# A decoder layer on 8 cores: own columns of x copied on the chip, and the ada matrix laid out and loaded in pairs of chunks

## The chip, the cores and the metric

The kernel runs as one program on the 8 cores of one Trainium2 chip. Each core has TensorE (PE), VectorE (DVE), ScalarE (ACT), GpSimd (POOL) and SyncE (SP), its own on-chip memory, and 16 DMA engines. The metric is device time in microseconds of the slowest core. Core n computes 64 of the 512 tokens and reads what it needs of the others itself; the cores exchange nothing.

## The reference

One decoder layer, batch 1, 512 tokens, width 1024, all in float32. Cut to what is computed:

```python
ada = silu(c) @ w_ada + b_ada                       # 1024 -> 6 * 1024
sh1, sc1, g1, sh2, sc2, g2 = split(ada, 6)
h = rmsnorm(x, norm1_g) * (1 + sc1) + sh1
z = h @ w_in + b_in
hm = mlstm(conv and silu of q, k; v; gates)         # 4 heads of 128
ha = dsa(q, k, v; the 128 best keys of each query)  # 8 heads of 64
y = concat(headnorm(hm) * sigmoid(mo), headnorm(ha)) @ w_out
x = x + g1 * y
h2 = rmsnorm(x, norm2_g) * (1 + sc2) + sh2
q = h2 @ w_peer_q                                   # 8 heads of product keys
e, gate = the 16 best of 128 * 128 experts per head and token
x = x + g2 * sum(gate * gelu(h2 . u[e]) * v[e])
return rmsnorm(x, final_g)
```

## The kernel before

Each engine has its own program, written out by hand in order, and engines wait for one another on semaphores. Nearly all loads are issued by SP on one queue, in the order of the code, each after a wait for its buffer. The expert rows are fetched by POOL with indirect DMAs on a second queue.

Channels lie on the 128 partitions: x is 8 tiles `kb` of 128 channels by 512 tokens, the own 64 tokens being the last columns (`OWN0:`). The stages:

- **Start, to about 24 us.** x is loaded in four DMAs (semaphores `xq_in0` to `xq_in3`), squared and summed.
- **Input projection, to about 120 us.** The matrix `w_ada` comes in blocks of 128x1024 (512 KB). The 24 chunks of sh1, sc1 and g1 are reduced on DVE against silu(c) (`ada_sum`); SP loads them with `ada_load` into nine slots, between the weights `wa_raw`, `wqo_raw` and `wv_raw`. Nineteen of them (0 to 18) are issued ahead of the third `wv_raw`. For each tile kb DVE scales x, ACT makes `hs_hi`, `h_own` and `wa_hi`, DVE makes the low parts, PE multiplies. DVE then looks for the best keys.
- **Mixing, to about 160 us.** The 16 blocks of sc2 and sh2 (`ada_block(0)` to `ada_block(15)`) are multiplied on PE (`ada_product`, L1438), in the order 4 to 15, then 0 to 3; each block ends with a step of the semaphore `ada_mm`. SP loads blocks 4 to 7 into `ada_side`, 8 to 13 as three pairs into `ada_wide` (after `v_done`), 14 and 15 into `ada_side` again (after `ada_mm` 1 and 2), and 0 to 3 into `ada_raw` (each after a step of `ada_used`).
- **Own columns.** After `w_out`, DVE adds the product to the own columns of x. They have a buffer of their own, `x_own`, loaded a second time from memory by SP (L457) after the query weights of the first pair, the keys, and a wait for `k_ready`, since its buffer lies where the conv taps were. Behind it on the queue stand the query weights `wq` of pairs 1 to 3 and `wg`, the four loads of the g2 part of `w_ada`.
- **Experts, from about 170 us.** DVE picks the experts of a pair of heads (`route`). For each of 64 slots POOL fetches 128 rows of 8 KB (one per partition, L551) into a ring of 12 buffers; the first gather is issued when the first expert is known (`first`), the second when eight are (`eight`). DVE takes the dot products, ACT gelu and gate, PE adds the second halves into `y_bank`.

Of the kernel before, what the change touches and what calls it, by code (L numbers as in the profile page):

```python
# [16 lines left out]
D = 1024  # L17
T = 512
P = 128
KB = D // P  # L20
# [48 lines left out]
def ada_round(n):  # L69

    before = ada_slot(n)[1]
    return 1 if before is None else ada_round(before) + 1
# [30 lines left out]
def build_layer(nc, x_in, cols_in, rows_in, ada_in, w_a, w_qo, w_v, g2_in, wout_in, wq_in, keys_in, experts, out):  # L103
# [4 lines left out]
    def at(name, shape, offset, dt=fp32):  # L108
        size = 4
        for n in shape[1:]:  # L110
            size *= n
        assert BASE + offset + size <= 229344, (name, offset, size)
        return nc.alloc_sbuf_tensor_at(name, shape, dt, offset=BASE + offset)
# [6 lines left out]
    ada_raw = at("ada_raw", [P, ADA_RING, D], 50176)  # L120
    rows = at("rows", [4, 4, T], 0)
    taps = at("taps", [P, 2, CONV_W, T], 10240)
    x_own = at("x_own", [P, KB, OWN], 8192)
    zmisc = at("zmisc", [P, T], 8192)
    decay = at("decay", [P, NT, M_HEADS, OWN], 10240)
    sdec = at("sdec", [P, NT, M_HEADS, OWN], 14336)
# [20 lines left out]
    wqo_raw = at("wqo_raw", [P, WQO_SLOTS, WQO], A3)  # L147
    wv_raw = at("wv_raw", [P, WV_SLOTS, T], A3 + 12288)
    wv_lo = at("wv_lo", [P, WV_SLOTS, T], A3 + 18432, fp32r)
    qtap = at("qtap", [P, CONV_W, M_HEADS, OWN], A3)  # L150
    prob_t = at("prob_t", [P, 2, NT, P], A3 + 4096)
    num = at("num", [OWN, M_HEADS, M_DH + 1], A3 + 12288)
# [132 lines left out]
    with ctx:  # L285
# [18 lines left out]
        def ada_chunk(n):  # L304
            slot = ada_slot(n)[0]
            return ada_raw[:, slot, :] if slot < ADA_RING else ada_early[:, slot - ADA_RING, :]
# [9 lines left out]


        def block_sem(m):
            if m < ADA_RING + SIDE_SLOTS:
                return f"ada_in{m}"  # L320
            wide = m - ADA_RING - SIDE_SLOTS
            return f"ada_in{ADA_SLOTS - 1 + wide // 2}" if wide < WIDE_SLOTS else block_sem(ADA_RING + wide - WIDE_SLOTS)

        def block_round(m):
            if m < ADA_RING + SIDE_SLOTS:
                return ada_round({0: 20, 1: 21, 2: 22, 3: 23, 4: 18, 5: 19, 6: 15, 7: 16}[m]) + 1
            wide = m - ADA_RING - SIDE_SLOTS
            if wide >= WIDE_SLOTS:
                return block_round(ADA_RING + wide - WIDE_SLOTS) + 1
            return ada_round(17) + 1 if wide < 2 else 1  # L330
# [13 lines left out]
        @block.sync  # L344
        def _(sp):
            for k in range(4):
                sp.dma_start(x[:, 2 * k:2 * k + 2, :], x_in[:, 2 * k:2 * k + 2, :]).then_inc(S(f"xq_in{k}"), 16)

            def ada_load(n):

                slot, before = ada_slot(n)
                if before is not None:
                    sp.wait_ge(S("ada_used"), before + 1)
                sp.dma_start(ada_chunk(n), ada_in[n]).then_inc(S(f"ada_in{slot}"), 16)

            def block_load(m):

                sp.dma_start(ada_block(m), ada_in[ADA_DVE + m]).then_inc(S(block_sem(m)), 16)

            def block_pair(m):  # L360

                wide = m - ADA_RING - SIDE_SLOTS
                sp.dma_start(ada_wide[:, wide:wide + 2, :], ada_in[ADA_DVE + m:ADA_DVE + m + 2].rearrange("n p d -> p n d")
                             ).then_inc(S(block_sem(m)), 16)

            def wa_load(kb):
                if kb >= WA_SLOTS:
                    sp.wait_ge(S("a_done"), kb - WA_SLOTS + 1)
                sp.dma_start(wa_raw[:, kb % WA_SLOTS, :], w_a[kb]).then_inc(S(f"wa_in{kb % WA_SLOTS}"), 16)

            def wqo_load(kb):
                if kb >= WQO_SLOTS:
                    sp.wait_ge(S("qo_done"), kb - WQO_SLOTS + 1)
                sp.dma_start(wqo_raw[:, kb % WQO_SLOTS, :], w_qo[kb]).then_inc(S(f"wqo_in{kb % WQO_SLOTS}"), 16)

            def wv_load(kb):
                if kb >= WV_SLOTS:

                    sp.wait_ge(S("wv_low"), kb - WV_SLOTS + 1)
                sp.dma_start(wv_raw[:, kb % WV_SLOTS, :], w_v[kb]).then_inc(S(f"wv_in{kb % WV_SLOTS}"), 16)  # L380

            def wout_load(k):

                if k == 0:
                    sp.wait_ge(S("h_low"), KB)
                    sp.wait_ge(S("h_own"), KB)
                    sp.wait_ge(S("ada_used"), ADA_G1 + 4)
                sp.dma_start(wout[:, 2 * k:2 * k + 2, :], wout_in[:, 2 * k:2 * k + 2, :]).then_inc(S("wout_in"), 16)


            for n in range(2):
                ada_load(n)
            wa_load(0)
            ada_load(2)
            ada_load(3)
            wa_load(1)
            for n in range(4, 8):
                ada_load(n)
            wa_load(2)
            for n in range(8, 11):  # L400
                ada_load(n)
            wa_load(3)
            ada_load(11)
            ada_load(12)
            wa_load(4)
            ada_load(13)
            ada_load(14)
            wa_load(5)
            ada_load(15)
            wa_load(6)  # L410
            wa_load(7)
            ada_load(16)
            ada_load(17)
            wv_load(0)
            wqo_load(0)
            wv_load(1)
            ada_load(18)
            wv_load(2)
            wqo_load(1)
            ada_load(19)  # L420
            wqo_load(2)
            for n in range(20, 23):
                ada_load(n)
            wv_load(3)
            wqo_load(3)
            wv_load(4)
            wqo_load(4)
            wqo_load(5)
            wout_load(0)
            wv_load(5)  # L430
            wout_load(1)
            wqo_load(6)
            ada_load(23)
            wv_load(6)
            wqo_load(7)
            wv_load(7)
            wout_load(2)
            wout_load(3)
            for m in range(4, 8):
                block_load(m)  # L440

            sp.wait_ge(S("v_done"), NT)
            block_pair(8)
            block_pair(10)
            block_pair(12)
            for m in (14, 15):
                sp.wait_ge(S("ada_mm"), m - 13)
                block_load(m)
            for m in range(4):
                sp.wait_ge(S("ada_used"), ADA_G1 + 5 + m)  # L450
                block_load(m)
            sp.dma_start(wq[:, 0, :, :], wq_in[0]).then_inc(S("xq_in0"), 16)
            for side in range(2):
                sp.dma_start(keys[64 * side:64 * side + 64, :, :], keys_in[side]).then_inc(S("keys_in"), 16)

            sp.wait_ge(S("k_ready"), M_HEADS)
            sp.dma_start(x_own[:, :, :], x_in[:, :, OWN0:]).then_inc(S("x_own_in"), 16)  # L457
            for p in range(1, PAIRS):
                sp.wait_ge(S("ada_mm"), SIDE_SLOTS + 2 * p)
                sp.dma_start(wq[:, p, :, :], wq_in[p]).then_inc(S(f"xq_in{p}"), 16)  # L460

            def wg2_load(k):
                sp.dma_start(wg2[:, 2 * k:2 * k + 2, :], g2_in[:, 2 * k:2 * k + 2, :]).then_inc(S("end_in"), 16)


            sp.wait_ge(S("proj_done"), 1)
            wg2_load(0)
            wg2_load(1)
            sp.wait_ge(S("proj_done"), 3)
            wg2_load(2)  # L470
            wg2_load(3)

            sp.dma_start(row_end[:, :], rows_in[:, R_G2:R_END]).then_inc(S("end_in"), 16)
            sp.wait_ge(S("out_ready"), 1)
            sp.dma_start(out, y_end[:, :]).then_inc(S("out_saved"), 16)
            sp.wait_ge(S("out_saved"), 16)
# [89 lines left out]
        def _(act):  # L566
# [34 lines left out]
            for kb in range(KB):  # L601
                act.wait_ge(S("h_scaled"), kb + 1)
                A(hs_hi[:, kb, :], scaled[:, kb % 2, :], ACT.Identity, bias=sh1[:, kb:kb + 1]).then_inc(S("h_high"), 1)  # L603
                A(h_own[:, kb, :], scaled[:, kb % 2, WIN0:], ACT.Identity, bias=sh1[:, kb:kb + 1]
                  ).then_inc(S("h_own"), 1)
                wa_high(kb)

            def idx_relu(p):
                act.wait_ge(S("idx_dot"), p + 1)
# [188 lines left out]
        def _(dve):  # L798
# [261 lines left out]
            def ada_column(dst, v, c):  # L1060
# [9 lines left out]
            own.did(V.tensor_copy(x2_amp[:, :, OWN], sh2[:, :]))  # L1070
            own.do(V.scalar_tensor_tensor(out=amp2[:, :], in0=amp2[:, :], scalar=1.0, in1=cols[:, C_N2:C_N2 + KB],
                                          op0=ALU.add, op1=ALU.mult))
            dve.wait_ge(S("x_own_in"), 16)
            for k, c in enumerate(quarters):
                dve.wait_ge(S("proj_done"), k + 2)
                V.tensor_copy(proj[:, c], proj_bank[k][:, 0:D // 4]).then_inc(S("proj_out"), 1)
# [553 lines left out]
def lay_out(inputs):  # L1630
# [11 lines left out]
    def by_head(m):  # L1642
# [25 lines left out]
    shared = {  # L1668
        "cols": cols,
        "ada": np.concatenate([np.stack([blocks[n] for kb in range(KB) for n in (KB + kb, kb)]), blocks[2 * KB:3 * KB],  # L1670
                               w_ada[:, 4 * D:5 * D].reshape(KB, P, D), w_ada[:, 3 * D:4 * D].reshape(KB, P, D)]),
        "w_a": first(w_in).reshape(KB, P, WA),
        "w_qo": np.concatenate([w_in[:, mq], w_in[:, mo]], axis=1).reshape(KB, P, WQO),
        "w_v": w_in[:, mv].reshape(KB, P, T),
# [33 lines left out]
```

## Time and profile before

| | us |
|---|---|
| median of 3 timed runs (lowest, highest) | 388.18 (386.75, 388.86) |
| the profiled execution, as timed | 384.36 |
| its span on core 5, the slowest | 382.6 |
| shortest span of a core (core 0) | 374.5 |

The profile page is of core 5. A busy engine is one with an instruction running. The DMA share is the mean busy share of the core's 16 DMA engines, and GB/s is what they moved. The chain that ended last is followed back from the last instruction to what released it. Of the span, PE is busy 73%, DVE 62%, ACT 38% and POOL 27%; the core reads 117 MB, 67 of them expert rows.

### The profile page before, as it was taken

The numbers are of one execution on the slowest core, as the hardware profiler recorded it, in microseconds if no ns is written. First come the engines' busy times: TensorE is split into PE (matmuls) and PEld (weight loads), VectorE is DVE, ScalarE is ACT, GpSimd is POOL, SyncE is SP. The second block draws the span as 40 slices with busy tenths as digits, with TensorE's granted clock in tenths as the row PEclk, the third lists the DMA queues.
The fourth block names the chain that finished last, engine by engine and source line by source line (L and its number), as shares of the span: only waits on it lengthen the run. The fifth ranks groups of instructions, "written<-read, shape, count | busy, mean of one in ns | idle before, by whom it ended". The sixth has DMA issues, their size and how long they took to land.

```text
span 382.6 us, 4533 instructions; the slowest of 8 cores (374.5 to 382.6 us)
## 1 busy us (share of the span) xinstructions
PE 280.8 (73%) x1531; PEld 171.3 (45%) x1531; DVE 238.7 (62%) x559; ACT 146.9 (38%) x370; POOL 104.8 (27%) x104
## 2 busy tenths in 40 slices
PE   6798989999897999999616676547755174666664
PEld 1655656577676576688404233224222142222222
DVE  2679988399989573478597443783436943443352
ACT  1533233669645261113625232343233332222233
POOL 2000000063745000016732632217432073241000
PEclk9999999999998599999975869859975586555556
DMA  7999979969995699999999999999999999999990
GB/s 188 304 347 335 336 278 289 324 223 300 328 341 183 212 259 262 368 355 296 334 337 348 340 348 339 337 343 317 333 344 341 338 344 344 341 323 344 323 337 33
DMA packets 22491, 117.82 MB, mean 308 GB/s; under 512 B 3522, under 2 KB 3522, under 8 KB 12994
## 3 DMA queue, kind: packets, MB, share of 16 engines
q0 software_dynamic: 9504, 67.11, 51.4%
q1 hardware_dynamic: 12818, 50.35, 41.3%
q8 instruction: 12, 0.20, 0.2%
q14 instruction: 11, 0.09, 0.1%
q10 hardware_dynamic: 146, 0.07, 0.1%
HBM read 117.26 MB, written 0.26 MB: 307 GB/s over the span
## 4 chain that ended last, share of the span: by engine, by line
DMA 41%; DVE 23%; PE 22%; issue 5%; ACT 3%; POOL 2%; SPq 1%; POOLq 0%; DVEq 0%; ACTq 0%
DMA ring<-in_experts,expert 18%; DMA ring<-in_experts,half_row 8%; DMA ring_more<-in_experts,expert 8%; PE bank L1591 5%; DMA wv_raw<-in_w_v 3%; DMA wa_raw<-in_w_a 3%; DVE score L934 2%; DVE best L932 2%; DMA x<-in_x 2%; PE bank L1424 2%; PE bank L1408 2%; PE bank L1438 1%; PE bank L1238 1%; POOL ring L551 1%; PE bank L1383 1%
## 5 line engine op out<-in xcount | busy, mean ns | idle before, releaser
L1591 PE MATMUL bank<-ring,diag 128*64 128x256 f32 x352 | 67.1, 517 | 52.3 <-ACT diag L788 52.0
L1194 DVE CUSTOM_DVE_ANT_0 dot_junk<-ring,h_tok 128x1024 f32<-128x1024 f32 x44 | 53.3, 1224 | 56.6 <-DMA ring<-in_experts,expert 55.3
L551 POOL DMA_INDIRECT ring<-in_experts,expert x42 | 48.2, 1149 | 106.1 <-PE bank L1591 55.4
L1591 PEld LDWEIGHTS bank<-ring,diag 128*64 128x64 f32 x352 | 34.3, 180 | 87.9 <-issue 85.2
L1591 PE MATMUL bank<-ring_more,diag 128*64 128x256 f32 x160 | 33.5, 547 | 28.4 <-ACT diag L788 28.3
L784 ACT ACTIVATE gelu<-dots 128x1 f32<-128x1 f32 x64 | 12.8, 201 | 92.1 <-DVE dots L1194 92.1
L1194 DVE CUSTOM_DVE_ANT_0 dot_junk<-ring_more,h_tok 128x1024 f32<-128x1024 f32 x20 | 24.3, 1224 | 27.7 <-DMA ring_more<-in_experts,expert 27.4
L1591 PEld LDWEIGHTS bank<-ring_more,diag 128*64 128x64 f32 x160 | 16.1, 189 | 45.9 <-issue 44.7
L551 POOL DMA_INDIRECT ring_more<-in_experts,expert x20 | 23.3, 1165 | 32.9 <-PE bank L1591 31.3
L788 ACT ACTIVATE diag<-half_sum,coef 128x64 f32<-128x64 f32 x64 | 22.3, 348 | 9.0 <-PE bank L1591 7.0
L526 POOL TENSOR_TENSOR wv_lo<-wv_raw,wv_hi 128x512 fp32r<-128x512 f32 x3 | 4.7, 1607 | 74.4 <-DVE score L908 74.4
L1225 PE MATMUL bank<-hs_hi,wa_hi 128*128 128x512 f32 x48 | 19.9, 415 | 2.8 <-DVE wa_lo L876 2.8
L785 ACT ACTIVATE coef<-gelu,gate 128x1 f32<-128x1 f32 x64 | 18.8, 294 | 2.1
L504 POOL TENSOR_TENSOR taps<-taps 128x511 f32<-128x511 f32 (+2 forms) x12 | 16.0, 1336 | 10.7 <-ACT taps L622 10.1
L1227 PE MATMUL bank<-hs_lo,wa_hi 128*128 128x512 f32 x48 | 18.8, 391 | 0.0
L1226 PE MATMUL bank<-hs_hi,wa_lo 128*128 128x512 f32 x48 | 18.7, 390 | 0.0
L1614 PE MATMUL bank<-wg,silu_rep 128*64 128x512 f32 x32 | 18.6, 679 | 0.0
L1225 PEld LDWEIGHTS bank<-hs_hi,wa_hi 128*128 128x128 f32 x48 | 9.0, 187 | 12.5 <-issue 9.1
L814 DVE CUSTOM_DVE_ANT_0 ada_raw<-ada_raw,silu_bc 128x1024 f32<-128x1024 f32 x12 | 14.4, 1220 | 0.2 <-DVE rstd L808 0.2
L814 DVE CUSTOM_DVE_ANT_0 ada_early<-ada_early,silu_bc 128x1024 f32<-128x1024 f32 x12 | 14.3, 1219 | 0.0
L1225 PE MATMUL bank<-wv_hi,hs_hi 128*128 128x512 f32 x32 | 13.4, 418 | 0.4 <-DVE wv_lo L941 0.4
L603 ACT ACTIVATE hs_hi<-scaled,sh 128x512 fp32r<-128x512 f32 x8 | 5.8, 725 | 19.9 <-DVE scaled L865 19.9
(291 smaller groups left out, 517.9 us busy)
## 6 DMA issues: line engine op xcount, KB each, us to landing
ada_raw<-in_ada SPq DMA_DIRECT2D x16, 512.0 KB, 13.3
wa_raw<-in_w_a SPq DMA_DIRECT2D x8, 896.0 KB, 10.6
ada_early<-in_ada SPq DMA_DIRECT2D x12, 512.0 KB, 13.7
wqo_raw<-in_w_qo SPq DMA_DIRECT2D x8, 512.0 KB, 10.1
wout<-in_wout SPq DMA_DIRECT2D x4, 1024.0 KB, 12.5
wq<-in_wq SPq DMA_DIRECT2D x4, 1024.0 KB, 12.0
wg<-in_g SPq DMA_DIRECT2D x4, 1024.0 KB
ada_side<-in_ada SPq DMA_DIRECT2D x6, 512.0 KB, 15.0
```

The costliest lines, as they stand in the source:

```text
L504: ins = pool.tensor_tensor(acc, acc, taps[:, c % 2, back, 0:T - back], ALU.add)
L551: pool.indirect_dma_start(out=ring_slot(n), out_offset=None, in_=experts, in_offset=bass.IndirectOffsetOnAxis(ap=expert[:, pair, k:k + 1], ...
L784: own.do(A(gelu[:, n:n + 1], dots[:, n:n + 1], ACT.Gelu))
L785: own.do(A(coef[:, n:n + 1], gelu[:, n:n + 1], ACT.Copy, scale=gate[:, pair, k:k + 1]))
L788: A(diag[:, n % 2, :], half_sum[:, 0:OWN], ACT.Copy, scale=coef[:, n:n + 1]).then_inc(S("diag"), 1)
L814: V.tensor_tensor_reduce(out=chunk, in0=chunk, in1=silu_bc[:, :], scale=1.0, scalar=0.0, op0=ALU.mult, op1=ALU.add, accum_out=ada_acc[:, n ...
L1194: V.tensor_tensor_reduce(out=dot_junk[:, n % 2, :], in0=ring_slot(n)[:, 0:D], in1=h2_tok[:, :], scale=1.0, scalar=0.0, op0=ALU.mult, op1=A ...
L1225: mm(dst, a_hi, b_hi, start=start, stop=False, skip_group_check=True)
L1226: mm(dst, a_lo, b_hi, start=False, stop=False, skip_group_check=True)
L1227: return mm(dst, a_hi, b_lo, start=False, stop=stop, skip_group_check=True)
L1591: ins = mm(y_bank[k][below(half), 0:D // 4], diag[:, n % 2, :], v[:, c], start=(n == 0), stop=(n == SLOTS - 1))
L1614: ins = mm(end_bank[0][below(k), :], silu_rep[:, kb, :], wg2[:, kb, c], start=(kb == 0), stop=False)
```

## The change

1. `x_own` is no longer loaded. ACT copies the own columns out of x in the loop over kb, after the third `wa_hi`, into a buffer that nothing else uses; DVE waits for that copy.
2. In memory the ada matrix now lies in pairs of chunks: row p of chunk 2k is followed by row p of chunk 2k+1, 8 KB together. A single chunk is then 128 pieces of 4 KB that begin 8 KB apart (before: one run of 512 KB, read as 128 pieces of 4 KB).
3. Blocks 4 to 15 are loaded as six pairs in pieces of 8 KB. Before, blocks 8 to 13 came in pairs in pieces of 4 KB, and 4 to 7, 14 and 15 singly. Blocks 14 and 15 now wait together for the second step of `ada_mm`. Blocks 0 to 3 and the 24 chunks for DVE still come singly.

```diff
-    x_own = at("x_own", [P, KB, OWN], 8192)
+    x_own = at("x_own", [P, KB, OWN], A3 + 24576)
         def block_sem(m):
+            if m < ADA_RING:
+                return f"ada_in{m}"
             if m < ADA_RING + SIDE_SLOTS:
-                return f"ada_in{m}"
+                return f"ada_in{m // 2 * 2}"
...
-                sp.dma_start(ada_chunk(n), ada_in[n]).then_inc(S(f"ada_in{slot}"), 16)
+                sp.dma_start(ada_chunk(n), ada_in[n // 2, :, n % 2, :]).then_inc(S(f"ada_in{slot}"), 16)
             def block_load(m):
-                sp.dma_start(ada_block(m), ada_in[ADA_DVE + m]).then_inc(S(block_sem(m)), 16)
+                n = ADA_DVE + m
+                sp.dma_start(ada_block(m), ada_in[n // 2, :, n % 2, :]).then_inc(S(block_sem(m)), 16)
             def block_pair(m):
-                wide = m - ADA_RING - SIDE_SLOTS
-                sp.dma_start(ada_wide[:, wide:wide + 2, :], ada_in[ADA_DVE + m:ADA_DVE + m + 2].rearrange("n p d -> p n d")
-                             ).then_inc(S(block_sem(m)), 16)
+                if ADA_RING + SIDE_SLOTS <= m < ADA_RING + SIDE_SLOTS + WIDE_SLOTS:
+                    slot, home = m - ADA_RING - SIDE_SLOTS, ada_wide
+                else:
+                    slot, home = m - ADA_RING if m < KB else 0, ada_side
+                sp.dma_start(home[:, slot:slot + 2, :], ada_in[(ADA_DVE + m) // 2]).then_inc(S(block_sem(m)), 16)
...
-            for m in range(4, 8):
-                block_load(m)
+            block_pair(4)
+            block_pair(6)
             sp.wait_ge(S("v_done"), NT)
             block_pair(8)
             block_pair(10)
             block_pair(12)
-            for m in (14, 15):
-                sp.wait_ge(S("ada_mm"), m - 13)
-                block_load(m)
+            sp.wait_ge(S("ada_mm"), 2)
+            block_pair(14)
...
-            sp.wait_ge(S("k_ready"), M_HEADS)
-            sp.dma_start(x_own[:, :, :], x_in[:, :, OWN0:]).then_inc(S("x_own_in"), 16)
...
                 wa_high(kb)
+                if kb == 2:
+                    act.wait_ge(S("xq_in2"), 16)
+                    A(x_own[:, :, :], x[:, :, OWN0:], ACT.Copy).then_inc(S("x_own"), 1)
...
-            dve.wait_ge(S("x_own_in"), 16)
+            dve.wait_ge(S("x_own"), 1)
...
-                               w_ada[:, 4 * D:5 * D].reshape(KB, P, D), w_ada[:, 3 * D:4 * D].reshape(KB, P, D)]),
+                               w_ada[:, 4 * D:5 * D].reshape(KB, P, D), w_ada[:, 3 * D:4 * D].reshape(KB, P, D)])
+            .reshape(-1, 2, P, D).transpose(0, 2, 1, 3),
```

On SP's queue, from the blocks of the mixing stage to the loads of g2, this stands before; `wg_73` is `wg2`, and `x2`, `x3`, `x4` at the end count loads in a row:

```order
L358 DMA ada_side<-in_ada 128x1024 x4
L363 DMA ada_wide<-in_ada 128x2x1024 x3
L358 DMA ada_side<-in_ada 128x1024 x2
L358 DMA ada_raw<-in_ada 128x1024 x4
L452 DMA wq<-in_wq 128x2048
L454 DMA keys<-in_keys 64x1024 x2
L457 DMA x_own<-in_x 128x8x64
L460 DMA wq<-in_wq 128x2048 x3
L463 DMA wg_73<-in_g 128x2048 x4
```

And this after:

```order
L369 DMA ada_side<-in_ada 128x2048 x2
L369 DMA ada_wide<-in_ada 128x2048 x3
L369 DMA ada_side<-in_ada 128x2048
L361 DMA ada_raw<-in_ada 128x1024 x4
L456 DMA wq<-in_wq 128x2048
L458 DMA keys<-in_keys 64x1024 x2
L462 DMA wq<-in_wq 128x2048 x3
L465 DMA wg_72<-in_g 128x2048 x4
```

The load of x_own is gone from between the keys and `wq`; the six single blocks of `ada_side` have become three pairs, and a pair is one row of 2048 elements per partition where it was two of 1024.

On ACT, in the loop over the tiles kb of the input projection (the third and fourth turn), this stands after:

```order
L605 ACTIVATE hs_hi<-scaled,sh_139 128x512
L606 ACTIVATE h_own<-scaled,sh_139 128x68
L592 ACTIVATE wa_hi<-wa_raw 128x768
L611 ACTIVATE x_own<-x 128x512
L605 ACTIVATE hs_hi<-scaled,sh_139 128x512
L606 ACTIVATE h_own<-scaled,sh_139 128x68
L592 ACTIVATE wa_hi<-wa_raw 128x768
```

The row of x_own is new; before, the fourth `hs_hi` followed the third `wa_hi` directly.

## Rows read from the trace of the kernel before

**Rows 1.** The page's head, of the slowest core.

```profile
span 382.6 us, 4533 instructions; the slowest of 8 cores (374.5 to 382.6 us)
```

**Rows 2.** The page's part 4: shares of the chain by line.

```profile
DMA ring<-in_experts,expert 18%; DMA ring<-in_experts,half_row 8%; DMA ring_more<-in_experts,expert 8%; PE bank L1591 5%; DMA wv_raw<-in_w_v 3%; DMA wa_raw<-in_w_a 3%; DVE score L934 2%; DVE best L932 2%; DMA x<-in_x 2%; PE bank L1424 2%; PE bank L1408 2%; PE bank L1438 1%; PE bank L1238 1%; POOL ring L551 1%; PE bank L1383 1%
```

**Rows 3.** Stretches, core 5: length, busy of five engines; clock, DMA share, GB/s last.

```profile
2.00:11.00 9.00, 5.78 (x6) 1.66 (x6) 2.66 (x4) 2.85 (x4) 1.22 (x6) 1.00 0.96 231
22.00:28.00 6.00, 5.26 (x19) 3.24 (x19) 4.67 (x8) 1.99 (x4) 0.00 (x0) 1.00 1.00 342
104.00:109.00 5.00, 5.00 (x28) 3.89 (x27) 4.78 (x7) 2.18 (x4) 3.11 (x3) 1.00 0.99 309
112.00:116.00 4.00, 3.56 (x14) 2.11 (x14) 3.25 (x8) 2.52 (x6) 1.02 (x2) 1.00 0.93 380
120.00:130.00 10.00, 9.33 (x36) 7.55 (x36) 5.91 (x13) 5.61 (x10) 0.54 (x2) 0.56 0.97 307
...
154.00:160.00 6.00, 6.00 (x52) 3.54 (x48) 1.32 (x8) 0.00 (x0) 0.00 (x0) 1.00 1.02 392
...
200.00:360.00 160.00, 95.44 (x464) 46.13 (x464) 85.11 (x200) 52.57 (x172) 57.58 (x49) 0.68 0.99 338
```

**Rows 4.** The chain in order of time: start, us, what.

```profile
59.87 13.06 DMA wv_raw<-in_w_v
...
177.12 13.91 DMA ring<-in_experts,expert
```

**Rows 5.** POOL in order of time, core 5: start, us; idle before, releaser.

```profile
170.01 1.12 POOL L551 DMA_INDIRECT ring<-in_experts,expert  x1 [44.29 <-DVE expert L1170]
173.49 0.95 POOL L551 DMA_INDIRECT ring<-in_experts,expert  x1 [2.35 <-DVEq L1177]
```

**Rows 6.** SP in order of time, core 5: start, us, issues.

```profile
98.66 2.47 SPq L358 DMA_DIRECT2D ada_side<-in_ada  x4
...
132.00 1.19 SPq L358 DMA_DIRECT2D ada_side<-in_ada  x2
133.24 7.50 SPq L358 DMA_DIRECT2D ada_raw<-in_ada  x4
...
142.69 0.60 SPq L457 DMA_DIRECT2D x_own<-in_x  x1
```

**Rows 7.** DMA packets of core 5 in 150 to 154 us.

```profile
DMA packets 1155, 0.98 MB, mean 245 GB/s; under 512 B 1047, under 2 KB 1047, under 8 KB 1087
```

**Rows 8.** Queues, core 5, in 172:174, then 174:176: packets, MB, share (q0 gathers, q1 loads).

```profile
q0 software_dynamic: 33, 0.27, 51.3%
q1 hardware_dynamic: 57, 0.34, 43.4%
...
q0 software_dynamic: 74, 0.61, 97.1%
```

**Rows 9.** Core 6: span, POOL's first issues; loads in 168:170; DMA tenths in 172:174.

```profile
core 6 of [0, 1, 2, 3, 4, 5, 6, 7], span 380.3 us
...
166.87 1.12 POOL L551 DMA_INDIRECT ring<-in_experts,expert  x1 [43.31 <-DVE expert L1170]
170.35 0.95 POOL L551 DMA_INDIRECT ring<-in_experts,expert  x1 [2.35 <-DVEq L1177]
...
q1 hardware_dynamic: 3, 0.00, 0.1%
...
DMA  0400300000000699909990099000090954300000
```

**Rows 10.** ACT in order of time, core 5: the third wa_hi and what follows.

```profile
34.83 0.83 ACT L590 ACTIVATE wa_hi<-wa_raw 128x768 fp32r<-128x768 f32 x1
38.82 0.72 ACT L603 ACTIVATE hs_hi<-scaled,sh 128x512 fp32r<-128x512 f32 x1 [3.15 <-DVE scaled L865]
```

**Rows 11.** PE in order of time, core 5: the products with the ada blocks.

```profile
130.85 3.64 PE L1438 MATMUL bank<-ada_side,silu_c 128*32 128x256 f32 x32
...
143.52 2.80 PE L1438 MATMUL bank<-ada_wide,silu_c 128*32 128x256 f32 x48
```

More of the change, by code:

```diff
@@ L325, in block_round @@
             if m < ADA_RING + SIDE_SLOTS:
-                return ada_round({0: 20, 1: 21, 2: 22, 3: 23, 4: 18, 5: 19, 6: 15, 7: 16}[m]) + 1
+                return ada_round({0: 20, 1: 21, 2: 22, 3: 23, 4: 18, 5: 18, 6: 15, 7: 15}[m]) + 1
             wide = m - ADA_RING - SIDE_SLOTS
```

## The prediction

> **What bounds the kernel now.** I read the page's head first, then the chain that ended last by line, then the table of stretches, and only then single transfers. The profiled execution took 384.36 us, of which 382.6 us are the span of the slowest core, core 5 [rows 1], and 1.8 us lie around it. It stands 3.8 us (1.0%) under the median of the three timed runs, 388.18 us, whose spread is 386.75 to 388.86. I work each term out in us on core 5's span and take the sum off the median unscaled, since 1% of a term of one or two us is nothing.
>
> The chain by line [rows 2] gives 34% of the span to gathers of expert rows and only 8% to earlier loads. The stretch 200 to 360 us shows why: the DMA share is 0.99 at 338 GB/s [rows 3]. From the first gather on, the kernel waits for one thing, the moving of 67 MB of expert rows. So the last stretch ends when its bytes are through, and it can be made shorter only by starting the unbroken stream earlier.
>
> What sets that start? In order of time the chain has a DMA step at 59.87 us (wv_raw, 13.06 us), and then none until the gathers [rows 4]. Between 73 and 170 us it runs over DVE, PE and ACT. The first gather is issued at 170.01 us, the second only at 173.49 us, because POOL waits for the second piece of routing [rows 5]. The first wait is put down to DVE, not to a transfer.
>
> **x_own, the load that goes.** It is one DMA, issued at 142.69 us [rows 6], of 1024 pieces of 256 bytes: 64 columns of four bytes for each of 8 tiles in each of 128 partitions. The stretch 150 to 154 us shows them, 1047 of its 1155 packets being under 512 bytes [rows 7]. That stretch moves 0.98 MB, of which 0.26 MB are x_own. The other 0.72 MB would take 1.8 us at the 392 GB/s of the next stretch, or 2.1 us at the 338 GB/s of the gathers [rows 3]. So x_own holds the engines for 1.9 to 2.2 us; I take 2.0. If its bytes alone counted it would be 0.26 MB / 392 GB/s = 0.7 us, the lower bound.
>
> Nobody waits for x_own itself, since the chain has no DMA step here [rows 4]. What its removal does is let wq and wg behind it on the queue end earlier by 2.0 us. Before, these still compete with the first gather: in 172 to 174 us the load queue moves 57 packets and the gather queue 33, and in 174 to 176 us the gather queue has the engines alone with 74 [rows 8]. A gather is 128 packets of 8 KB, one per partition. By 176 us 107 are through, and the other 21 at 37 per us take until 176.6. Then the second gather starts, with no hole.
>
> Take 2.0 us of loads away and the first gather would be through at 174.6 at the earliest, but the second is issued at 173.49 whatever the loads do. Core 6 shows what happens then, because its loads are through when its gathers start (3 load packets in 168 to 170 us): its second gather is issued at 170.35 us, and in the 40 slices of 172 to 174 us packets set in again at the 14th, 172.65 us [rows 9]. That is 2.3 us from issue to data. On core 5 the second gather can thus not move data before 173.49 + 2.3 = 175.8 us. **The gain is 176.6 - 175.8 = 0.8 us, not 2.0.** The rest becomes a hole in front of the second gather. After that POOL needs about 1 us for each further issue [rows 5], less than the engines need to move one (1.05 MB at 338 GB/s is 3.1 us), so no third hole follows. Bounds: 0, if the second gather's data come a little later than core 6's; 2.0, if it comes early enough or the routing moves too.
>
> **x_own, the copy that comes.** One ACT copy of 128x512 stands behind the third wa_hi. A row of that size, hs_hi, takes 0.72 us. ACT ends that wa_hi at 34.83 + 0.83 = 35.66 us and starts its next work at 38.82 us after 3.15 us idle, waiting for DVE [rows 10]. The copy and its wait (for x, which has been there since the squares) fit in. Cost 0; without that cover, 0.7 us, since the next hs_hi feeds the chain. Its new place overlaps nothing that lives then, so it no longer waits for the keys.
>
> **Blocks 4 to 15 in pairs.** Blocks 8 to 13 are used from 143.52 us, 14 and 15 right after them, blocks 4 to 7 from 130.85 us [rows 11]. Blocks 4 to 7 have been on the queue since 98.66 us [rows 6], and the chain has no DMA step there [rows 4]. So any change of their speed is hidden; cost 0. Does a piece of 8 KB move faster at all? In 154 to 160 us, pieces of 8 KB run at 392 GB/s, in 112 to 116 us pieces of 4 KB at 380, and in 120 to 130 us again pieces of 4 KB at 307 [rows 3]. No: the spread within one size is larger than between the two.
>
> One of these edits adds a wait: blocks 14 and 15 now go together after the second product, where 14 went after the first. Four products take 3.64 us [rows 11], so half a MB starts 0.9 us later than the 132.00 us of before [rows 6]. Behind that wait on SP stand the four reloads of ada_raw, which waited for DVE until 133.24 anyway. It may push the loads back by up to 0.9 us and leaves 1.1 of the 2.0 us; since only 0.8 can be used, it costs 0.
>
> **The layout of all 24 chunks for DVE.** Each is still 128 pieces of 4 KB, but the pieces now lie 8 KB apart in memory, where they followed each other. The trace has no such transfer, and this one isn't hidden: the queue is served in order, 19 chunks (10 MB) stand ahead of the third wv_raw, and that one is on the chain [rows 4]. Bounds by the nearest rows: chunks 4 to 7 as they are run at 342 GB/s (22 to 28 us). wout, pieces of 8 KB that lie 32 KB apart, runs at 309 (104 to 109 us), x, pieces of 4 KB that lie 16 KB apart, at 231 (2 to 11 us, which holds the start of the program as well) [rows 3]. The 10 MB take 29.2 us at 342 and 32.4 at 309: a price between 0 and 3.2 us, and 14 us by x. I take 0, because the contiguous pairs of 120 to 130 us ran at 307, as slow as wout, so that rate goes with the moment and not with the pitch; and nothing in it argues for a gain.
>
> The page "DMA: Bandwidth & Descriptors" of the Trainium skill (section "Latency and other measured facts") speaks against the layout: copies whose rows lie 512 KiB apart reach 207 GB/s, and 103 to 164 at 2 to 8 MiB, where padding restores the rate. By its mildest figure the 10 MB would take 48 us, 19 us more, an estimate; the pitch here is 8 KB, far under the page's, and no run here shows it.
>
> **Sum.** -0.8 (gathers) + 0 (copy) + 0 (pairs) + 0 (layout) = -0.8 us; 388.18 - 0.8 = **387.4 us**.
>
> **The rivals.** (A) *All 2.0 us come through*: then 386.2 us. For it speaks that the engines are full from 154 us on, so less work should mean an earlier end. Against it speaks the hole of core 6 [rows 9]; that core's span, 380.3 us from a first gather at 166.87, is no shorter, counted from that gather, than core 5's (213.4 and 212.6 us) [rows 1, 5, 9]. (B) *Nothing comes through*, 388.2 us: a hole in the stream is made up further on. The same two numbers speak for it, 0.8 us apart though core 6 has the hole and core 5 has not; the share of 0.99 from 200 us on, which leaves no room for it, speaks against. (C) *The layout slows the early loads*: at wout's rate +3.2 - 0.8, thus 390.6 us. It passes half a per cent of a loss when 10 MB take 2.7 us longer, at 313 GB/s, 8% under today's 342. For it: x's row. Against it: the 307 GB/s of contiguous pairs. (D) *The edit doesn't do what it says*, since pieces of 8 KB are cut into smaller ones: the pairs are hidden either way, so the time is that of my forecast.
>
> **How the numbers follow.** The forecast with (D) 0.50, (A) 0.18, (B) 0.21, (C) 0.11. A measurement of this kernel tells about 0.5% (1.9 us) from no change, so the bounds are 386.2 and 390.1. (A) sits on the lower one: I count 0.10 of it as faster, and 0.11 of the others, for the runs' own spread of 1 us to either side. Of (C) 0.08 is slower, with 0.02 from the rest. Faster 0.21, same 0.69, slower 0.10. The range reaches from (A) less the spread, 385.0, to (C) short of its full price, 390.0; under 1 in 5 is left out.
>
> **What would show it.** In the new profile: x_own's packets under 512 bytes gone from 150 to 154 us, and the last load ending near 172 us on core 5; the first and second gather issued 3.5 us apart as now; a stretch with a DMA share well under 0.9 just ahead of the second gather on cores that had none; the ACT copy between two idle times with hs_hi unmoved; 22 to 28 us still at about 340 GB/s. The prediction is wrong if the first gather itself is issued more than 1 us earlier or later on most cores, or if the early stretches run under 315 GB/s.

## The result, and the profile after

The changed kernel takes **395.71 us** (median of 4 runs, 393.76 to 396.89) beside 387.69 us for the kernel before (4 runs, 386.75 to 388.86). The ratio is 1.0228, 95% interval 1.0175 to 1.0282: 2.3% slower, about 8 us. Forecast were 387.4 us, with 390.0 as the upper end. In some runs of any kernel one part of the cores is granted a lower clock and the time is longer: ratios here leave such runs out, and the medians in the table of experiments take them in.

The head of the changed kernel's page; the slowest core is core 3.

```profile
span 393.9 us, 4530 instructions; the slowest of 8 cores (384.5 to 393.9 us)
```

The span is 11.3 us longer than that of [rows 1], but the profiled execution of the kernel before was a quick one, 384.36 us beside a median of 387.69; the loss to be explained is the 8 us of the medians. The chain in order of time (start, us, what) has a longer step early on. First the kernel before, core 5:

```profile
37.77 10.38 DMA wa_raw<-in_w_a
```

and the changed kernel, core 3:

```profile
37.00 13.88 DMA wa_raw<-in_w_a
...
169.43 5.12 PE bank L1536 x24
...
179.44 1.12 POOL ring L553
...
182.91 0.94 POOL ring L553
```

The first gather is issued at 179.44 us, against 170.01 on the slowest core before [rows 5]; the two gathers stand 3.47 us apart, as they did. From the first gather to the end it is 214.5 us (393.9 - 179.44), against 212.6 before. So nearly all of the loss is there before the gathers start, and the stretch of 67 MB takes nearly what it took.

Where does it arise? The stretches of the kernel before, core 5 (length, busy of PE, PEld, DVE, ACT, POOL; clock, DMA share, GB/s last):

```profile
28.00:36.00 8.00, 6.85 (x31) 4.74 (x30) 7.93 (x15) 3.41 (x6) 0.00 (x0) 1.00 1.01 331
36.00:44.00 8.00, 8.00 (x34) 4.82 (x33) 7.58 (x17) 1.81 (x3) 0.00 (x0) 1.00 1.00 343
44.00:52.00 8.00, 7.24 (x32) 5.07 (x31) 6.26 (x13) 2.36 (x4) 0.00 (x0) 1.00 1.00 338
```

and of the changed kernel, core 3:

```profile
22.00:28.00 6.00, 5.64 (x18) 3.10 (x18) 5.44 (x10) 1.70 (x3) 0.00 (x0) 1.00 1.03 363
28.00:36.00 8.00, 6.87 (x30) 4.72 (x29) 7.93 (x17) 4.04 (x7) 0.00 (x0) 1.00 0.97 250
36.00:44.00 8.00, 7.37 (x31) 4.17 (x29) 6.05 (x11) 1.81 (x3) 0.00 (x0) 1.00 0.99 317
44.00:52.00 8.00, 5.40 (x22) 3.50 (x22) 4.35 (x10) 1.81 (x3) 0.00 (x0) 1.00 0.98 307
...
184.00:186.00 2.00, 2.00 (x22) 1.86 (x14) 1.83 (x8) 1.07 (x3) 1.61 (x2) 0.81 0.44 115
...
200.00:360.00 160.00, 101.02 (x476) 49.05 (x478) 89.30 (x232) 54.21 (x177) 60.78 (x54) 0.63 0.99 338
```

Between 28 and 52 us the engines are as busy as before (share 0.97 to 0.99) and move less: 250, 317 and 307 GB/s against 331, 343 and 338. Over these 24 us that is 7.0 MB against 8.1, or 3.3 us of transfer at 338: about half of what core 3 turns out to lose in the loading (below). Where the other half arises these stretches don't show. A busy DMA share therefore doesn't mean a full rate. On all eight cores the stretch 28 to 36 us fell, to 250 to 304 GB/s from 327 to 344. From 200 us on the rate is the same, 338 GB/s [rows 3].

One row of DVE that comes right behind the loading of the first matrices (zk), one later (decay) and the one that releases the first gather (expert), in order of time (start, us, what). Before, core 5, then core 3:

```profile
79.24 2.62 DVE L918 TENSOR_TENSOR zk<-zk,valid 128x28 f32<-128x28 f32 x4
...
122.19 1.22 DVE L977 TENSOR_TENSOR decay<-wcol,bank 128x1024 f32<-128x1024 f32 x1
...
169.57 0.15 DVE L1170 CAST expert<-expert_f 128x1 uint32<-128x1 f32 x1
...
75.90 2.29 DVE L918 TENSOR_TENSOR zk<-zk,valid 128x28 f32<-128x28 f32 x4 [0.24 <-ACT zk L638]
...
120.03 1.22 DVE L977 TENSOR_TENSOR decay<-wcol,bank 128x1024 f32<-128x1024 f32 x1
...
164.96 0.15 DVE L1170 CAST expert<-expert_f 128x1 uint32<-128x1 f32 x1
```

After, again core 5, then core 3:

```profile
84.27 2.37 DVE L923 TENSOR_TENSOR zk<-zk,valid 128x28 f32<-128x28 f32 x4 [0.17 <-ACT zk L643]
...
126.98 1.22 DVE L982 TENSOR_TENSOR decay<-wcol,bank 128x1024 f32<-128x1024 f32 x1
...
174.67 0.15 DVE L1175 CAST expert<-expert_f 128x1 uint32<-128x1 f32 x1
...
81.94 2.29 DVE L923 TENSOR_TENSOR zk<-zk,valid 128x28 f32<-128x28 f32 x4 [0.25 <-ACT zk L643]
...
126.08 1.22 DVE L982 TENSOR_TENSOR decay<-wcol,bank 128x1024 f32<-128x1024 f32 x1
...
179.00 0.15 DVE L1175 CAST expert<-expert_f 128x1 uint32<-128x1 f32 x1
```

On core 5 all three are later by the same 5 us (5.03, 4.79, 5.10). On core 3 the first two are later by 6.0 us, the third by 14.0. Over all eight cores these rows average 77.1 and 83.9 us (zk), 120.5 and 127.1 (decay), 166.3 and 174.8 (expert): +6.8, +6.6, +8.5. So **6.8 of the 8.5 us arise before zk**, in the loading, and are carried to the first gather unchanged. These are averages of one execution each; in the run with the layout alone, below, the three are 85.9, 129.7 and 175.2 us, so +8.8, +9.2 and +9.0, and there, on the average, no more is lost between zk and the first gather.

The other 1.7 come late and mostly on single cores: behind decay core 3 loses 8.0 us more, which is 1.0 of the average, and core 5 only 0.3. Two stretches of the changed kernel, core 3, and the second of them on core 5:

```profile
160.00:170.00 10.00, 9.82 (x68) 7.20 (x67) 3.97 (x17) 1.98 (x9) 0.00 (x0) 0.78 0.95 298
170.00:178.00 8.00, 8.00 (x37) 6.17 (x37) 3.53 (x10) 0.45 (x2) 0.00 (x0) 0.50 0.52 177
...
170.00:178.00 8.00, 7.34 (x63) 6.15 (x62) 6.72 (x34) 1.68 (x5) 1.12 (x1) 1.00 0.99 335
```

Core 3 is granted 0.50 (the 1.2 GHz level) there, core 5 1.00 (2.4 GHz), and the 24 products of L1536 in the chain above take 5.12 us. The same products in the chain of the kernel before, core 5, with a clock of 1.00 from 160 to 170 us:

```profile
163.60 2.68 PE bank L1531 x24
```

That core 3 fell to the lower level because its loads came late was not tried.

### The profile page after: what moved, and what is told of

Its sections match the earlier page's. It is cut to its first block, busy times and chain, and to the rows that moved or that the text cites. A ratio compares the mean times of both kernels' runs of the same rounds, so it can differ in the third digit from the quotient of the medians.

```text
span 393.9 us, 4530 instructions; the slowest of 8 cores (384.5 to 393.9 us)
## 1 busy us (share of the span) xinstructions
PE 298.7 (76%) x1531; PEld 182.6 (46%) x1531; DVE 240.1 (61%) x559; ACT 147.6 (37%) x371; POOL 102.2 (26%) x104
## 4 chain that ended last, share of the span: by engine, by line
DMA 38%; PE 26%; DVE 24%; issue 5%; ACT 4%; POOL 3%; POOLq 0%; DVEq 0%; SPq 0%; ACTq 0%
DMA ring<-in_experts,expert 17%; DMA ring<-in_experts,half_row 8%; DMA ring_more<-in_experts,expert 7%; PE bank L1596 4%; DMA wa_raw<-in_w_a 4%; DVE score L939 3%; DVE best L937 3%; PE bank L1230 2%; PE bank L1429 2%; PE bank L1231 2%; PE bank L1232 2%; DMA x<-in_x 2%; POOL ring L553 2%; PE bank L1536 2%; PE bank L1443 1%
## 5 line engine op out<-in xcount | busy, mean ns | idle before, releaser
L1596 PE MATMUL bank<-ring,diag 128*64 128x256 f32 x352 | 71.4, 546 | 43.5 <-ACT diag L793 42.3
L553 POOL DMA_INDIRECT ring<-in_experts,expert x42 | 46.3, 1102 | 114.4 <-PE bank L1596 57.6
L1596 PEld LDWEIGHTS bank<-ring,diag 128*64 128x64 f32 x352 | 36.3, 190 | 82.0 <-issue 78.1
L1596 PE MATMUL bank<-ring_more,diag 128*64 128x256 f32 x160 | 34.6, 564 | 28.2 <-ACT diag L793 28.2
L553 POOL DMA_INDIRECT ring_more<-in_experts,expert x20 | 22.4, 1119 | 34.1 <-PE bank L1596 32.0
L1619 PE MATMUL bank<-wg,silu_rep 128*64 128x512 f32 x32 | 21.0, 760 | 0.0
L1231 PE MATMUL bank<-hs_hi,wa_lo 128*128 128x512 f32 x48 | 19.5, 406 | 0.0
L506 POOL TENSOR_TENSOR taps<-taps 128x511 f32<-128x511 f32 (+2 forms) x12 | 16.8, 1406 | 8.8 <-ACT taps L627 8.1
L1554 PE MATMUL bank<-h2d,wq 128*128 128x128 f32 x96 | 13.8, 313 | 0.0
```

The lines of the kernel that those rows point to most:

```text
L506: ins = pool.tensor_tensor(acc, acc, taps[:, c % 2, back, 0:T - back], ALU.add)
L553: pool.indirect_dma_start(out=ring_slot(n), out_offset=None, in_=experts, in_offset=bass.IndirectOffsetOnAxis(ap=expert[:, pair, k:k + 1], ...
L1231: mm(dst, a_lo, b_hi, start=False, stop=False, skip_group_check=True)
L1554: ins = mm(query_bank[p % 2][:, h * P:(h + 1) * P], wq[:, p, kb, h * P:(h + 1) * P], h2d[:, kb, :, :].rearrange("p a t -> p (a t)"), start ...
L1596: ins = mm(y_bank[k][below(half), 0:D // 4], diag[:, n % 2, :], v[:, c], start=(n == 0), stop=(n == SLOTS - 1))
L1619: ins = mm(end_bank[0][below(k), :], silu_rep[:, kb, :], wg2[:, kb, c], start=(kb == 0), stop=False)
```

## The experiments

All are the kernel before with one thing altered (two in the row of copy and pairs); D is 1024, so a row of a chunk is 4 KB. The edits are cut to their main lines: names such as `chunk_pairs` and `padded` stand for views of the ada matrix as that run lays it out, and the host's rearranging isn't shown. Ratios are to the kernel before in the same series, whose medians were 387.66, 387.88 and 387.44 us.

| what is altered | us, median | ratio, 95% interval |
|---|---|---|
| x_own copied on the chip | 386.75 | 0.998, 0.9953 to 1.0008 |
| 24 chunks in pairs, pitch 8 KB | 399.3 | 1.0279, 1.0237 to 1.032 |
| twelve blocks as six pairs of 8 KB pieces | 388.7 | 0.9995, 0.9966 to 1.0025 |
| copy and six pairs | 387.24 | 1.0002, 0.9977 to 1.0027 |
| chunks in threes, pitch 12 KB | 387.6 | 1.0004, 0.9959 to 1.0048 |
| chunks n and n + 12 in a pair, pitch 8 KB | 400.72 | (4 runs, no interval) |
| pitch 8 KB, 4 KB of each unused | 398.19 | 1.0293, 1.0207 to 1.038 |
| pitch 4 KB + 256 B | 389.48 | 0.9992, 0.9938 to 1.0047 |
| chunks in fours, pitch 16 KB | 399.26 | (4 runs, no interval) |
| pairs, halves swapped in every second partition | 387.71 | 0.9993, 0.9967 to 1.0019 |

**The copy alone.** x_own moves to its new place and its load goes:

```diff
-            sp.wait_ge(S("k_ready"), M_HEADS)
-            sp.dma_start(x_own[:, :, :], x_in[:, :, OWN0:]).then_inc(S("x_own_in"), 16)
...
+                if kb == 2:
+                    act.wait_ge(S("xq_in2"), 16)
+                    A(x_own[:, :, :], x[:, :, OWN0:], ACT.Copy).then_inc(S("x_own"), 1)
```

> The kernel before with the copy of the own columns on ACT in place of the second load, nothing else. Theory 1 (the layout of the 24 chunks costs the time): this part costs nothing and gains at most what the tail lets through, 0 to 2 us, 0.8 us by the prediction (ratio 0.998); the last load ends about 2 us nearer to the first gather. Theory 2 (the copy delays the input projection on ACT, or the loads behind x_own collide with something once they come earlier): 2 us or more slower, up to the whole 8 us.

Its ratio leaves between 1.8 us of gain and 0.3 us of loss. The packets of its core 5 in 150 to 154 us, which answer to [rows 7]:

```profile
DMA packets 199, 1.36 MB, mean 340 GB/s; under 512 B 26, under 2 KB 26, under 8 KB 42
```

The small pieces are gone, and the stretch moves 1.36 MB where it moved 0.98, at the rate of the rest. Its queues in 172 to 174 us, against 33 and 57 packets in [rows 8], with the first gather issued at 168.99 us instead of 170.01:

```profile
q0 software_dynamic: 50, 0.41, 78.3%
q1 hardware_dynamic: 26, 0.13, 18.4%
```

Loads still run 4 to 5 us after the first gather is issued, as before, so the hole that was to eat 1.2 of the 2.0 us doesn't open on this core. On core 3 of the changed kernel, whose loads had ended, a hole does stand there: 184 to 186 us above, share 0.44, with the second gather issued at 182.91 us. What became of the 2.0 us in the run with the copy alone is not settled: the interval reaches from nearly the whole term to none of it.

**The layout of the chunks alone.** The host stores chunks 2k and 2k + 1 row by row next to each other; blocks and x_own stay.

```diff
-                sp.dma_start(ada_chunk(n), ada_in[n])
+                sp.dma_start(ada_chunk(n), chunk_pairs[n // 2, :, n % 2, :])   # pieces of 4 KB, 8 KB apart
```

> The kernel before with the 24 chunks for DVE read as 4 KB pieces that begin 8 KB apart (pairs of chunks interleaved by row); the 16 blocks and x_own as before. Theory 1: the whole loss, 7 to 10 us slower (ratio 1.018 to 1.026), the rate from 28 to 52 us falls from about 340 to 300 GB/s or less, and the third wv_raw lands some 7 us later. Theory 2: within 1 us of the kernel before.

Stretches of this run, its slowest core, 7:

```profile
28.00:36.00 8.00, 6.57 (x28) 4.49 (x28) 7.42 (x15) 2.56 (x5) 0.00 (x0) 1.00 0.98 255
...
44.00:52.00 8.00, 5.87 (x19) 3.71 (x18) 5.55 (x11) 1.81 (x3) 0.00 (x0) 0.79 0.95 210
52.00:60.00 8.00, 5.86 (x26) 3.85 (x25) 3.71 (x8) 1.81 (x3) 0.00 (x0) 1.00 0.99 370
```

The whole loss, with nothing else changed, and a little more than the 1.018 to 1.026 expected: 255 and 210 GB/s where the kernel before has 331 and 338. Not every stretch pays: 52 to 60 us ran at 370. ACT shows how this reaches the chain, in order of time (start, us, what; idle before, releaser). This run:

```profile
38.66 0.84 ACT L590 ACTIVATE wa_hi<-wa_raw 128x768 fp32r<-128x768 f32 x1 [2.55 <-DMA wa_raw<-in_w_a]
...
46.23 0.84 ACT L590 ACTIVATE wa_hi<-wa_raw 128x768 fp32r<-128x768 f32 x1 [4.08 <-DMA wa_raw<-in_w_a]
...
55.40 0.84 ACT L590 ACTIVATE wa_hi<-wa_raw 128x768 fp32r<-128x768 f32 x1 [5.67 <-DMA wa_raw<-in_w_a]
...
69.26 0.83 ACT L590 ACTIVATE wa_hi<-wa_raw 128x768 fp32r<-128x768 f32 x1
```

wa_raw, whose own layout nobody touched, comes late: between 20 and 60 us its loads take 14.5 us from issue to landing (median of 4), where core 5 of the kernel before has 10.3 (of 5). They stand among the chunks on the queue; whether they only wait for these or are slowed themselves isn't shown. The last of the eight wa_hi starts at 69.26 us, and on core 5 of the kernel before at 62.25:

```profile
62.25 0.83 ACT L590 ACTIVATE wa_hi<-wa_raw 128x768 fp32r<-128x768 f32 x1
```

**The six pairs alone.**

```diff
-            for m in range(4, 8):
-                block_load(m)
+            block_pair(4)
+            block_pair(6)
...
-            for m in (14, 15):
-                sp.wait_ge(S("ada_mm"), m - 13)
-                block_load(m)
+            sp.wait_ge(S("ada_mm"), 2)
+            block_pair(14)
```

> The kernel before with blocks 4 to 15 in six pairs of 8 KB pieces, blocks 14 and 15 waiting together; the 24 chunks and blocks 0 to 3 each one run of 512 KB as before, x_own loaded as before. Theory 1: 0 us (at most 1 us either way). Theory 3 (the wait of blocks 14 and 15 or larger pieces hold up what stands behind them): 1 us or more slower.

No difference: 0.9995, within 0.4% to either side. Pieces of 8 KB bring nothing that could be measured here, and the later wait costs nothing that could.

**Copy and pairs, chunks contiguous**: the changed kernel without the layout of the 24 chunks, first with few runs, then with more.

> The changed kernel with the 24 chunks and blocks 0 to 3 in runs of 512 KB again: copy on ACT and six pairs of 8 KB pieces stay. Theory 1: the loss is gone, 0 to 2 us faster than the kernel before, 0.8 us by the prediction, so 8 to 10 us faster than the changed kernel. Theories 2 and 3: the loss stays in whole or in part.

> The kernel before with the copy and the six pairs, its 24 chunks contiguous: the changed kernel without the layout of the chunks. If the two parts add (copy -0.8 us, pairs +0.0 to +0.8 by their own runs): 386.7 to 387.9 us, ratio 0.996 to 1.001. If they hinder one another, as the unclear 389.7 us of the first try would have it: 389 to 390 us, ratio 1.004 or more.

The first series gave 389.66 us from 4 runs (387.08 to 397.8), too few to tell; the second 387.24 from 12, ratio 1.0002. The two parts don't hinder one another, and together they are worth nothing that can be measured. None of these versions is shown to beat the kernel before.

**Which pitch?** Chunks in groups of three instead of two:

```diff
-                sp.dma_start(ada_chunk(n), ada_in[n])
+                sp.dma_start(ada_chunk(n), chunk_triples[n // 3, :, n % 3, :])   # pieces of 4 KB, 12 KB apart
```

> The kernel before, with the 24 chunks for DVE interleaved by row in groups of three: 4 KB pieces that begin 12 KB apart, each chunk spread over 1.5 MB. Theory H (half the memory: pieces 8 KB apart all lie in one half of what serves the memory, so a chunk alone in flight runs at about half rate, some 180 GB/s on each core): 12 KB apart they alternate between both halves, so no loss, within 1.5 us of the kernel before. Rival N (any source that isn't one run is slower): a loss of 5 us or more. Rival T (the first chunk to touch a region pays, its sibling doesn't): the first of each three slow, so a loss of 5 us or more too.

387.6 us: no loss at 12 KB. So it isn't that a load's pieces don't follow each other in memory. Its slowest core, 0, in 28 to 36 us:

```profile
28.00:36.00 8.00, 6.88 (x30) 4.74 (x29) 7.89 (x17) 3.41 (x6) 0.00 (x0) 1.00 0.98 331
```

**Is it the neighbour, loaded just before?** Once the pair is made of chunks n and n + 12, whose loads lie far apart in time; once the other 4 KB of each 8 are never read at all; and once the rows are only 256 B further apart.

```diff
-                sp.dma_start(ada_chunk(n), ada_in[n])
+                sp.dma_start(ada_chunk(n), chunk_pairs[n % 12, :, n // 12, :])   # the run with n + 12
+                sp.dma_start(ada_chunk(n), padded[n, :, 0:D])     # rows of D + 1024 words; of D + 64 in the third run
```

> The kernel before, with chunk n interleaved by row with chunk n+12: 4 KB pieces 8 KB apart as in the changed layout, but chunks 0 to 11 lie all in the first halves and 12 to 23 all in the second. Theory H: no neighbour on the queue uses the other half, so nearly every chunk runs slow, 12 to 18 too; a loss of more than twice the 10.8 us of neighbours in pairs. Rival T: 0 to 11 slow, 12 to 23 at full rate, a loss of about the same 8 to 12 us. Rival N: about the same loss as with neighbours in pairs.

> The kernel before, with each of the 24 chunks alone at a pitch of 8 KB, 4 KB of every 8 unused. Theory H: as with far siblings, all chunks slow, a loss of more than 20 us, and the two runs within 2 us of each other. Rival T: all chunks are first to touch their region, so a loss larger than with far siblings.

> The kernel before, with each of the 24 chunks alone in rows of 4 KB + 256 bytes (the 256 bytes unused). Theory H: the pieces lie in both halves, no loss, within 1.5 us of the kernel before. Rival N: slower by 5 us or more, since the source isn't one run.

400.72 us (median of 396.15, 398.74, 402.69 and 407.14), 398.19 and 389.48 us (ratio 0.9992). The loss needs no neighbour, since it is about as large without one; 4 KB that a load leaves out do not cost by themselves, since 8 KB left out (pitch 12 KB) are free. That left a power of two as the pitch. The loss I had expected of the first two, over 20 us, was too large by half, so not every chunk pays.

The neighbour does matter for where the loss arises. First the layout run, core 7, then the run with 4 KB of each 8 unused, core 1, both the slowest cores:

```profile
22.00:28.00 6.00, 5.69 (x17) 3.21 (x18) 4.38 (x8) 2.61 (x5) 0.00 (x0) 1.00 1.02 386
...
22.00:28.00 6.00, 4.94 (x18) 3.27 (x18) 4.38 (x8) 2.59 (x5) 0.00 (x0) 1.00 1.01 283
```

Over the eight cores this stretch has 365 to 392 GB/s with the neighbour next on the queue, 273 to 324 with it twelve chunks away, 275 to 314 without one, and 339 to 353 in the kernel before. So what one load's pieces share can't be the whole condition: which loads are near one another in time enters as well.

**One address bit, or more?** Groups of four; and pairs at 8 KB in which every second partition holds its two halves in the other order, so that each load takes as many lower as upper halves.

```diff
-                sp.dma_start(ada_chunk(n), ada_in[n])
+                sp.dma_start(ada_chunk(n), chunk_fours[n // 4, :, n % 4, :])     # pieces of 4 KB, 16 KB apart
+                # the other run: two partitions share 16 KB, words s = 0, 3 (even n) or 1, 2 (odd n) of its four 4 KB
+                sp.dma_start(ada_chunk(n), swapped[n // 2, :, 1:3, :] if n % 2 else swapped[n // 2, :, 0:4:3, :])
```

> The kernel before with its 24 chunks laid out in groups of four: 4 KB pieces at a pitch of 16 KB, so that a chunk load touches one 4 KB in four. Theory A (which 4 KB of an aligned 8 KB an address lies in decides, and this alone): as costly as a pitch of 8 KB, 397 to 401 us. Theory B (each further address bit that all pieces of a load share takes away as much again): the 10 to 12 us that a pitch of 8 KB costs double, 408 us or more. Theory C (it was something about two, the chunks being read in twos, not about the pitch): as with groups of three, 387.7 us, within 2.

> The kernel before with its 24 chunks in pairs as in the layout run, two chunks in each 8 KB, but every second partition holds the two halves in the other order: a load still touches half of its 1 MB range in 4 KB pieces, yet as many of them in the lower 4 KB of an aligned 8 KB as in the upper. Theories A and B (the shared address bit decides): the loss goes, 387.7 us, within 2. Rival D (a load that leaves out half of its range is slow when the range is built of 8 KB, whichever half is left out): 397 to 401 us as before.

399.26 us for the fours: as much as the pairs, not twice. 387.71 us with the halves swapped: the loss is gone, though each load still takes 4 KB out of every 8. The same stretches, fours (core 0):

```profile
28.00:36.00 8.00, 7.12 (x30) 4.97 (x31) 7.89 (x17) 2.67 (x5) 0.00 (x0) 1.00 1.00 259
...
44.00:52.00 8.00, 5.31 (x22) 3.50 (x22) 5.61 (x11) 1.81 (x3) 0.00 (x0) 1.00 0.97 215
```

and swapped halves (core 4):

```profile
28.00:36.00 8.00, 6.87 (x30) 4.75 (x29) 7.93 (x16) 3.41 (x6) 0.00 (x0) 1.00 0.99 327
...
44.00:52.00 8.00, 8.00 (x34) 5.69 (x35) 6.99 (x14) 2.24 (x5) 0.00 (x0) 1.00 0.98 326
```

This pair of runs narrows it down most. **In these runs the loss comes when the 4 KB pieces of each chunk load all lie in the same half of the 8 KB they belong to**, and doesn't when they are spread over both. One rival is left: in every slow run the pieces are also evenly spaced at a power of two of 8 KB or more, and in no fast one. A pitch of 24 KB, which keeps the half and isn't a power of two, would tell the two apart and wasn't tried.

## Why the prediction was wrong

**The step that failed is the layout of the 24 chunks**, "I take 0, because the contiguous pairs of 120 to 130 us ran at 307, as slow as wout, so that rate goes with the moment and not with the pitch". The layout alone costs 2.8% (1.0279), some 10.8 us, and the changed kernel without it costs nothing (1.0002). That this is more than the 2.3% of the whole change isn't explained; the two intervals overlap (1.0237 to 1.032, 1.0175 to 1.0282). The bounds that stood there, 0 to 3.2 us by wout and 14 by x, held it; the value taken, 0, was short by all of it, and rival (C), with the right mechanism, was priced at 3.2 us and given 0.11.

The wrong turn was the choice of the nearest row. wout looked nearest because its rate was typical. But its pieces are 8 KB long, so each takes in both halves, and by the last runs it is no neighbour of this layout. x is one: pieces of 4 KB, all 16 KB apart, as in the groups of four. It had 231 GB/s [rows 3], and the fours ran at 259 and 215. I had set that row aside because it holds the start of the program; how much of its low rate is the start and how much the pitch no run here separates. That two stretches share a rate (307 and 309 GB/s) said nothing on their causes.

The page "DMA: Bandwidth & Descriptors" of the Trainium skill (section "Latency and other measured facts") pointed the right way: rows at a large power of two apart are slow, and a padded pitch restores the rate. I dismissed it because its smallest pitch is 512 KiB. Here the trace agrees in kind, far below that pitch: 255 GB/s at 8 KB and 259 at 16 KB, in 28 to 36 us. Its cure differs in size, since the page found 192 bytes of padding not enough, at a pitch of 4 MiB, and 4 KiB enough. Here 256 bytes on rows of 4 KB, a pitch that is no power of two, cost nothing (0.9992), and 4 KB of padding, which makes the pitch 8 KB, is itself the loss (1.0293).

**The price.** The prediction reckoned 10 MB at one lower rate. By the rows, the average over the cores is 6.8 us up to zk, which is carried to the first gather in full, and 1.7 behind it, in which the lower clock of core 3 has a part. The chain step it leaned on, wv_raw at 59.87 us [rows 4], was not the only place to look: already wa_raw, at 37.00 us, takes 13.88 us on core 3 where it took 10.38 on core 5 before.

**The load that goes.** The 2.0 us are right: without x_own's 0.26 MB the stretch 150 to 154 us moved 0.72 MB before and 1.36 with the copy alone, and the 0.64 MB between them take 1.9 us at its 340 GB/s. That 0.8 of them come through is neither shown nor excluded (0.9953 to 1.0008). A hole where the prediction put it stands on core 3 of the changed kernel, and not on core 5 with the copy alone.

**The copy: right.** ACT of the changed kernel, core 3, in order of time:

```profile
35.06 0.62 ACT L611 ACTIVATE x_own<-x 128x512 f32<-128x512 f32 x1
38.01 0.72 ACT L605 ACTIVATE hs_hi<-scaled,sh 128x512 fp32r<-128x512 f32 x1 [2.33 <-DVE scaled L870]
```

It takes 0.62 us (0.72 was assumed), and ACT still waits 2.33 us for DVE behind it, of the 3.15 in [rows 10].

**The pairs: right.** 0.9995 with them alone. The 48 products with the wide blocks take 2.80 us in the changed kernel and wait for no transfer, as in [rows 11]. Rival (D) thus never mattered.

**What would show it.** Both signs named for the failure came: early stretches under 315 GB/s, and a first gather issued late, with expert 3.7 to 14.0 us later on all eight cores. But the stretch I had named for the layout, 22 to 28 us, ran at 363; the loss lies right behind it.

## What to carry to other kernels

When a layout interleaves matrices that are loaded apart, ask what the addresses of all pieces of one load then have in common: here the same 4 KB half of every 8 KB cost 2.8% of the kernel, and groups of three, 256 bytes of padding, or the halves swapped in every second row gave it back. When a bound has two ends far apart, choose the neighbour by what the new transfer shares with it (length and spacing of the pieces), not by how usual its rate looks. Read GB/s beside the DMA share: the share stayed at 0.97 to 1.00 while the rate fell by a quarter.

## What the runs showed of the hardware

- Loads of 128 pieces of 4 KB at a pitch of 8 or 16 KB took 28 to 36 us down to 250 to 259 GB/s on the slowest cores, with the DMA share at 0.97 to 1.00 (292 GB/s in the run with 4 KB of each 8 unused, which was slow from 22 us on); at 12 KB, 4 KB + 256 B or 8 KB with swapped halves 327 to 340 GB/s.

The 340 are of the run with 256 B of padding, core 0:

```profile
28.00:36.00 8.00, 6.87 (x31) 4.74 (x30) 7.93 (x16) 3.47 (x6) 0.00 (x0) 1.00 1.01 340
```

- A pitch of 16 KB isn't seen to cost more than one of 8 KB: 399.26 against 399.3 us.
- Not every stretch with such loads is slow: 386 GB/s in 22 to 28 us of the layout run, where 283 were left with no neighbour. Which loads collide, and whether the cores of the chip hinder each other in it, stays open; that the memory behind one of the halves is what runs short is an inference that no run here tested.
